# A two-layer mLSTM and mixture-of-experts trunk on one core: token copies made from h, selection by rank, mean square by one-column matmuls

## The chip, the cores and the metric

The kernel runs on one core of a Trainium2 chip. The metric is the device time in microseconds (us) of one execution. A core has TensorE (PE), VectorE (DVE), ScalarE (ACT), GpSimd (POOL) and SyncE (SP), which here only issues DMAs. The engines run at the same time and wait for each other on semaphores; each works off its own instructions in the order in which they are written.

## The reference

Two layers over 272 tokens (16 learned ones and 256 of the input) of width 1024, in float32. Each layer is a mixer and a mixture of experts; the part that matters here is the second, with T = 272:

```python
h = h + hybrid_mixer(rmsnorm(h, norm_mix), w_in, b_if, conv_w, mh_gain, w_out)
t = rmsnorm(h, norm_ffn)                                  # y = h * rsqrt(mean(h*h) + EPS) * g
gl = t @ w_group + b_group                                # 4 groups
gp = softmax(gl);  g_val, g_idx = top_k(gp, 1)            # the group with the largest logit, first of equals
el_sel = (t @ w_router + b_router)[the 4 experts of that group]
top_v, top_i = top_k(el_sel, 2)                           # two experts of four
w = softmax(top_v) * g_val
hid = silu(t @ w_gate[e]) * (t @ w_up[e])                 # 256 wide, for each of the two chosen e of 16
h = h + sum over both e of w * (hid @ w_down[e])
```

After both layers a last RMSNorm.

## The kernel before

h lies transposed, as `h_t`: 128 partitions (features) by 8 blocks `k` by 272 tokens. Tokens are cut in three tiles of 128 (`TT = 3`); the third overlaps the second and holds 16 new tokens.

**Mixer.** 64 weight tiles of 128x1024 stream through a ring of seven buffers. Each is split for the multiplication in float16: ACT makes the high half (`hi_dense`), DVE the low half (`lo_dense`), and PE does three matmuls per block (`dense_step`, through `three`), 24 per tile. Before the first tile the input is normalised: ACT squares h (L681), PE sums the squares over features (`mean_square`), ACT takes logarithm and exponential (`rms`), DVE multiplies (`norm`, L838), ACT and DVE split the product in `x_hi` (`norm_hi`) and `x_lo` (L835). With the first tile PE also computes the mLSTM's gates from the same halves; a long chain on DVE follows on them (from L1004).

**Output tiles.** The last 8 of the 64 tiles, `m` = 0 to 7, are the output projection. DVE adds each result to block `m` of h (L1131, semaphore `h_mixed`). Two tiles behind, `turn_h(l, k)` on PE takes block `k`: three router matmuls with h as the weights (L1342, one for each token tile, 20 logits wide) and the transposes of h to token order (L1353) into the banks `wide`. With the third token tile's second half it waits until the last block.

**Routing.** When all of h is turned, ACT squares the six banks and sums along them (L710), DVE adds the two sums (L1141), POOL raises to the power -1/2 (L542). With that root DVE scales the logits and ACT writes the scaled tokens in float16 (`xn_hi`, L716). DVE selects with `first_max`, twice: the largest, its place counted down, the mask; 16 instructions from the logits to the mask `sel` (L1151 to L1191). PE counts each expert's tokens with triangular matmuls (L1613), DVE turns the counts into places (L1212) and compares them with 64 slots per expert (`pick`, L872, L878). DVE then writes the low halves of the tokens (`xn_low`, L1207). PE gathers the tokens of four experts, a quad, by multiplying `xn_hi` and `xn_lo` with `pick` (L1630, L1389), in all 40 matmuls of 256 columns. `slots_back` turns `pick` and brings the gate weights to the slots (L1413, L1421), and then the experts' matmuls begin (`gate_up`, L1462).

**Experts.** Four quads of two pairs per layer: gate and up matmuls in float32, sigmoid on ACT (L732), `silu` and `gate_hidden` on DVE (L923), a turn (L1433), the down matmuls in split float16, and the combination back into h. ACT and DVE split the down weights between these. The next quad's `pick` and gather are made inside a quad.

The instructions that the order of the program decides are these; no planner stands behind them. The lines of the start on ACT are

```python
for n in range(3):
    hi_dense(0, n)
for l in range(DEPTH):
    rms(l)
    norm_hi(l)
```

Of the kernel before, what the change touches and what calls it, by code (L numbers as in the profile page):

```python
# [29 lines left out]
F16 = mybir.dt.float16  # L30
BF16 = mybir.dt.bfloat16
# [28 lines left out]
R_START = [0, P, T - P]  # L60

# [86 lines left out]
def build(nc, h_in, params, norm_final, dense_w, moe_w, out):  # L148
    with ExitStack() as ctx:
# [44 lines left out]
        squared = norm_flat[:, 0:TT * 512].bitcast(BF16).rearrange("p (i c) -> p i c", i=2 * TT)  # L194
# [19 lines left out]
        ms_tok = sb("ms_tok", [P, 2, TT])  # L214
        rstd_tok = sb("rstd_tok", [P, TT])
        down_count = sb("down_count", [P, EXPERTS])
# [18 lines left out]
        gate_q = sb("gate_q", [P, 2, TT, 4], F16)  # L235
        slot_gate = sb("slot_gate", [P, 2])
# [24 lines left out]
        rt = scratch[:, RT_AT:PICK_AT].rearrange("p (i t e) -> p i t e", i=7, t=TT)  # L261
# [37 lines left out]
        ln_ready = sem("ln_ready")  # L299
        ms_tok_ready = sem("ms_tok_ready")  # L300
        ms_tok_summed = sem("ms_tok_summed")
# [90 lines left out]
        N_CONST = 11  # L392
# [112 lines left out]
        def _(pool):  # L505
# [16 lines left out]
            pool.wait_ge(zeroed, 4)  # L522
# [6 lines left out]
            for l in range(DEPTH):  # L529
# [11 lines left out]
                pool.wait_ge(ms_tok_summed, l + 1)  # L541
                pool.tensor_tensor(rstd_tok[:, :], ms_tok[:, 0, :], half[:, :], ALU.pow).then_inc(rstd_tok_ready, 1)  # L542

        @block.scalar
        def _(act):
# [91 lines left out]
            def spill_rounds(l, first, last):  # L637

                with act.Fori(first, last) as rd:
                    with act.Fori(0, QUADS) as q:  # L640
# [10 lines left out]
                        for p in range(2):  # L651
                            ins = act.activation(sg[:, p, :], acc[p][:, 0:D_EXPERT], ACT.Sigmoid)
# [29 lines left out]
            for n in range(3):  # L682
                hi_dense(0, n)
            for l in range(DEPTH):
# [17 lines left out]
                for m in range(3, KT):  # L702
                    hi_dense(l, HEADS * PER_HEAD + m)


                for side in range(2):
                    for t in range(TT):
                        i = side * TT + t
                        act.wait_ge(h_turned, l * 2 * TT + i + 1)
                        act.activation(squared[:, i, :], wide[side][t], ACT.Square, scale=D ** -0.5,  # L710
                                       accum_out=ms_tok[:, side, t:t + 1]).then_inc(ms_tok_ready, 1)

                act.wait_ge(rstd_tok_ready, l + 1)
                for side in range(2):
                    for t in range(TT):
                        act.activation(xn_hi[:, t, side * 512:(side + 1) * 512], wide[side][t], ACT.Copy,  # L716
                                       scale=rstd_tok[:, t:t + 1]).then_inc(xn_hi_ready, 1)
# [3 lines left out]

                take_gathered(l, l * QUADS, 0, early_ps)
                take_gathered(l, l * QUADS, 1)
                for q in range(QUADS):
                    qd = l * QUADS + q
                    for p in range(2):
# [5 lines left out]
                        act.activation(sg[:, p, :], acc[p][:, 0:D_EXPERT], ACT.Sigmoid).then_inc(sg_ready, 1)  # L732
# [38 lines left out]
        PREP, GATE, HEAD, ROUTE = 5, 6, 14, 32  # L771

        @block.vector
        def _(dve):
# [54 lines left out]
            def norm(i, gain, l=None):  # L829
# [7 lines left out]
                for k in range(KT):  # L837
                    dve.scalar_tensor_tensor(norm_buf[:, k, :], h_t[:, k, :], gain[:, k:k + 1], rstd[:, :],  # L838
                                             ALU.mult, ALU.mult).then_inc(x_ready, 1)
                    if l is not None and k:  # L840
                        low(k - 1)
                if l is not None:
                    low(KT - 1)

# [25 lines left out]
            def place_tokens(four):  # L870

                return dve.tensor_tensor(pick[:, :, :].rearrange("p t (e s) -> p t e s", e=4),  # L872
                                         place[:, :].unsqueeze(1).unsqueeze(1).broadcast_to([P, TT, 4, SLOTS]),
                                         pos1[:, :, four].unsqueeze(3).broadcast_to([P, TT, 4, SLOTS]), ALU.is_equal)
# [866 lines left out]
```

## Time and profile before

| | |
|---|---|
| device time, median of 3 runs | 739.9 us (739.89 to 740.33) |
| profiled execution: time, span | 739.87 us, 737.8 us |
| PE busy | 689.8 us, 93% |
| DVE busy | 457.4 us, 62% |
| ACT busy | 336.3 us, 46% |
| POOL busy | 18.3 us, 2% |
| granted TensorE clock, mean | 0.976 of full speed |
| DMA, mean | 232 GB/s |

The profile records one execution. The span is the time from its first to its last instruction; 2.1 us of the execution's time lie around it. Engines overlap, so busy times don't add up. The granted clock is the share of TensorE's full 2.4 GHz that the chip allows; 0.50 is 1.2 GHz. L with a number is a line of the kernel before, as printed above, except where the changed kernel is named.

### The profile page before, as it was taken

The page shows a single profiled execution, that of the slowest core. Times are in us where ns is not written, and L with a number is a line of the kernel's source. Part 1 is how long each engine was busy: PE and PEld are TensorE (multiplying, and loading weights), DVE is VectorE, ACT ScalarE, POOL GpSimd, SP SyncE. Part 2 cuts the span into 40 slices and gives each one's busy share as a digit, 9 for nine tenths or more (in the row PEclk, how much of TensorE's full clock was granted, in tenths as well). Part 3 has the DMA queues.
Part 4 walks back from the last instruction along what each step waited for, and adds up shares of the span by engine and source line. Part 5 has one row for each costly group of instructions (what it writes and reads, how often), then busy time and mean ns, then how long its engine had stood idle before and what let it go on. Part 6 is the DMA issues. An engine that isn't in the chain of part 4 may idle for free.

```text
span 737.8 us, 12999 instructions
## 1 busy us (share of the span) xinstructions
PE 689.8 (93%) x5278; PEld 490.4 (66%) x5278; DVE 457.4 (62%) x834; ACT 336.3 (46%) x579; POOL 18.3 (2%) x53
## 2 busy tenths in 40 slices
PE   6999999999995999999799999999999959999984
PEld 5688888888785454544467888888888834554532
DVE  6738566474653767756686664747656276757754
ACT  5374343353424462644647433444344164563633
POOL 2010000000000000000001000000000000000000
PEclk9999999999998799999999999999999969999998
DMA  9257849486420299998525494875735009999911
GB/s 342 79 170 267 332 124 409 143 287 209 143 86 1 104 412 409 409 409 340 199 79 166 150 408 137 320 287 189 268 97 190 1 1 362 409 409 409 408 56 59
DMA packets 48160, 171.15 MB, mean 232 GB/s; under 512 B 5472, under 2 KB 6496, under 8 KB 48096
## 3 DMA queue, kind: packets, MB, share of 16 engines
q1 hardware_dynamic: 48096, 170.26, 62.0%
q8 instruction: 45, 0.74, 0.4%
q14 instruction: 19, 0.16, 0.1%
HBM read 169.19 MB, written 1.05 MB: 231 GB/s over the span
## 4 chain that ended last, share of the span: by engine, by line
PE 76%; DVE 10%; issue 7%; ACT 4%; DMA 1%; SPq 0%; POOL 0%; POOLq 0%; ACTq 0%; DVEq 0%
PE acc L1462 15%; PE acc L1300 14%; PE acc L1302 13%; PE acc L1301 13%; PE num L1360 3%; PE num L1580 3%; PE num L1446 3%; DVE raw L867 3%; PE acc L1446 2%; PE b_s L1389 2%; DVE w_lo L805 1%; PE b_t L1389 1%; ACT norm_buf L623 1%; DMA raw<-dense_w 1%; ACT norm_buf L578 1%
## 5 line engine op out<-in xcount | busy, mean ns | idle before, releaser
L1300 PE MATMUL acc<-x_parts,w_hi 128*128 128x272 f16 x896 | 250.6, 280 | 0.3 <-ACT sig_m L614 0.3
L1302 PE MATMUL acc<-x_parts,w_lo 128*128 128x272 f16 x896 | 250.3, 279 | 0.0
L1301 PE MATMUL acc<-x_parts,w_hi 128*128 128x272 f16 x896 | 250.3, 279 | 0.0
L805 DVE SCALAR_TENSOR_TENSOR w_lo<-raw,w_hi 128x1024 f16<-128x1024 f32 x128 | 154.7, 1219 | 40.4 <-ACT w_hi L557 40.1
L557 ACT ACTIVATE w_hi<-raw 128x1024 f16<-128x1024 f32 x128 | 130.1, 1054 | 36.9 <-DMA raw<-dense_w 33.9
L1462 PE MATMUL acc<-m_raw,x_parts 128*64 128x512 f32 x512 | 113.4, 595 | 0.0
L1300 PEld LDWEIGHTS acc<-x_parts,w_hi 128*128 128x128 f16 x896 | 88.1, 98 | 22.8 <-issue 6.7
L1302 PEld LDWEIGHTS acc<-x_parts,w_lo 128*128 128x128 f16 x896 | 87.8, 98 | 16.2
L1301 PEld LDWEIGHTS acc<-x_parts,w_hi 128*128 128x128 f16 x896 | 87.7, 98 | 15.5
L1462 PEld LDWEIGHTS acc<-m_raw,x_parts 128*64 128x64 f32 x512 | 35.4, 137 | 66.8 <-issue 66.6
L867 DVE SCALAR_TENSOR_TENSOR raw<-raw,norm_buf 128x1024 f16<-128x1024 f32 x32 | 37.7, 1221 | 4.7 <-ACT norm_buf L623 4.7
L937 DVE TENSOR_TENSOR h_t<-num,h_t 128x272 f32<-128x272 f32 x64 | 26.8, 439 | 20.1 <-PE num L1360 19.3
L867 DVE SCALAR_TENSOR_TENSOR w_lo<-m_raw,w_hi 128x1024 f16<-128x1024 f32 x32 | 37.0, 1218 | 0.9 <-ACT w_hi L623 0.9
L1300 PE MATMUL acc<-y_hi,w_hi 128*128 128x272 f16 x128 | 35.7, 279 | 1.1 <-issue 1.1
L1065 DVE SCALAR_TENSOR_TENSOR u<-acc,scratch 128x272 f32<-128x272 f32 x16 | 7.0, 438 | 46.9 <-PE acc L1302 46.9
L1302 PE MATMUL acc<-y_hi,w_lo 128*128 128x272 f16 x128 | 35.7, 279 | 0.0
L1301 PE MATMUL acc<-y_lo,w_hi 128*128 128x272 f16 x128 | 35.7, 279 | 0.0
L604 ACT ACTIVATE v_flat<-num,stat 128x256 f32<-128x256 f32 x24 | 9.6, 473 | 56.2 <-DVE stat L1103 56.2
L1360 PE MATMUL num<-v_flat,y_hi 128*128 128x272 f16 x128 | 31.0, 280 | 3.2 <-DVE y_lo L933 2.5
L732 ACT ACTIVATE sig_m<-acc 128x256 f32<-128x256 f32 x16 | 6.1, 384 | 59.0 <-PE acc L1462 59.0
L623 ACT ACTIVATE norm_buf<-raw 128x1024 f16<-128x1024 f32 x32 | 31.9, 1048 | 0.0
L623 ACT ACTIVATE w_hi<-m_raw 128x1024 f16<-128x1024 f32 x32 | 31.1, 1052 | 0.0
(251 smaller groups left out, 875.1 us busy)
## 6 DMA issues: line engine op xcount, KB each, us to landing
m_raw<-moe_w SPq DMA_DIRECT2D x160, 512.0 KB, 11.2
raw<-dense_w SPq DMA_DIRECT2D x128, 512.0 KB, 4.6
raw<-moe_w SPq DMA_DIRECT2D x32, 512.0 KB, 15.2
h_t<-h_in SPq DMA_DIRECT2D x4, 272.0 KB, 3.3
out_t<-norm_buf SPq DMA_DIRECT2D x8, 128.0 KB, 2.1
prm_all<-params SPq DMA_DIRECT2D x1, 293.0 KB, 5.6
fin_gain<-norm_final SPq DMA_DIRECT2D x1, 4.0 KB, 4.2
```

What stands on the lines that cost most here:

```text
L557: act.activation(w_hi[:, slot, :], raw[:, raw_slot(n), :], ACT.Copy, scale=W_SCALE).then_inc(hi_done, 1)
L623: act.activation(down_hi[p][:, i, :], down_slot(p, i), ACT.Copy, scale=W_SCALE)\
L805: dve.scalar_tensor_tensor(w_lo[:, slot, :], raw[:, raw_slot(n), :], W_SCALE, w_hi[:, slot, :], ALU.mult, ALU.subtract).then_inc(lo_done, 1)
L867: dve.scalar_tensor_tensor(down_lo[p][:, i, :], down_slot(p, i), W_SCALE, down_hi[p][:, i, :], ALU.mult, ALU.subtract).then_inc(down_split, 1)
L937: return dve.tensor_tensor(h_t[:, m, :], num[:, (m + 2) % 3, 0:T], h_t[:, m, :], ALU.add)
L1300: pe.matmul(dst, hi, rhi, start=first, stop=False)
L1301: pe.matmul(dst, hi, rlo, start=False, stop=False)
L1302: return pe.matmul(dst, lo, rhi, start=False, stop=last)
L1360: mm = pe.matmul(num[:, (m + 2) % 3, 0:T], part[:, p, m * P:(m + 1) * P], back[:, p, :], start=(p == 0 and part is ys_hi), stop=(p == 1 an ...
L1389: mm = pe.matmul(bank[:, k % 2 * 4 * SLOTS:(k % 2 + 1) * 4 * SLOTS], part[:, t, k * P:(k + 1) * P], pick[:, t, :], start=(i == 0), stop=(i ...
L1446: mm = pe.matmul(y_ps(p, dh)[rows, :], hid_part[:, p, f, rows], w[:, f * 2 + e, dh * 512:(dh + 1) * 512], start=(f == 0 and part == 0), st ...
L1462: mm = pe.matmul(acc[p][e * SLOTS:(e + 1) * SLOTS, :], xg[:, k, at:at + SLOTS], gu_slot(p, kp * 2 + e)[:, k % 2 * 512:(k % 2 + 1) * 512], ...
```

## The change

Four things, all of them in both layers save the first.

1. **Start of layer 0.** ACT and DVE no longer do three weight tiles ahead of the first norm. `hi_dense` 0, 1, 2 stand inside `norm_hi`, before blocks 0, 3 and 6; `lo_dense` 0 behind the first low half and 1 and 2 behind the last. On PE tile 0's steps run two blocks behind the gates' steps.
2. **Mean square.** ACT squares each block of h as it is mixed (`square_h`, into `norm_buf`). `turn_h` has three more matmuls, the squares as weights (128x128, float32) and one column of `mean` as the moving side; the sum lands in `misc`. ACT takes logarithm and exponential of three columns. The six Squares, DVE's sum and POOL's power are gone. `turn_h` now runs one tile behind, and the last but one stands in the middle of the last tile's matmuls.
3. **Token copies.** `tokens_hi` and `tokens_low` write the float16 copies from h times 8, not from the normalised h, in three pieces of 512, 384 and 128 columns, as soon as the blocks are turned. The root is brought to the slots as a third column of `gate_q` and applied there, as the scale of the sigmoid, of `silu` and in the gates.
4. **Selection by rank.** In each set of four logits DVE counts for each member how many are larger, plus how many earlier ones are equal (`wins`, `ties`); the group is the one of rank 0, the experts are those of rank under 1.5. The weights of the gates are worked out behind the placing. `turn_slots` of a layer's first quad moves into the first pair's matmuls. Placing is two instructions by token tiles, then the low one.

```diff
             def norm_hi(l):
                 for k in range(KT):
+                    if l == 0 and k % 3 == 0:
+                        hi_dense(0, k // 3)
                     act.wait_ge(x_ready, l * KT + k + 1)
                     act.activation(x_hi[:, k, :], norm_buf[:, k, :], ACT.Copy).then_inc(x_hi_ready, 1)
...
-            for n in range(3):
-                hi_dense(0, n)
             for l in range(DEPTH):
                 rms(l)
                 norm_hi(l)
...
+                def square_h(k):
+
+                    act.wait_ge(h_mixed, l * KT + k + 1)
+                    act.activation(norm_buf[:, k, :], h_t[:, k, :], ACT.Square).then_inc(sq_tok_ready, 1)
+
+                def tokens_hi(piece, t):
+
+                    n_tiles = len(TILE_AT[l])
+                    side, a, b = PIECES[piece]
+                    act.wait_ge(h_turned, tiles_before(l) * len(PIECES) + piece * n_tiles + t + 1)
+                    if piece == 0:
+                        act.wait_ge(tiles_done, l * DENSE + HEADS * PER_HEAD + RING - TT + t + 1)
+                    act.activation(xn_hi[:, t, a:b], wide[side][t][:, a - side * 512:b - side * 512], ACT.Copy,
+                                   scale=X_SCALE).then_inc(xn_hi_ready, 1)
...
+                square_h(KT - 1)
+                act.wait_ge(ms_tok_ready, l + 1)
+                tok = rstd_tok[:, 0:len(TILE_AT[l])]
+                act.activation(tok, misc[:, MS_AT:MS_AT + len(TILE_AT[l])], ACT.Ln, bias=eps[:, 0:1])\
+                   .then_inc(ln_tok_ready, 1)
+                act.wait_ge(ln_tok_ready, l + 1)
+                act.activation(tok, tok, ACT.Exp, scale=-0.5).then_inc(rstd_tok_ready, 1)
...
-                        act.activation(sg[:, p, :], acc[p][:, 0:D_EXPERT], ACT.Sigmoid).then_inc(sg_ready, 1)
+                        act.wait_ge(slot_gate_ready, (qd + 1) * 2)
+                        act.activation(sg[:, p, :], acc[p][:, 0:D_EXPERT], ACT.Sigmoid, scale=slot_gate[:, p, 1:2])\
+                           .then_inc(sg_ready, 1)
...
+                    if m == KT - 1:
+                        for t in range(1, n_tiles):
+                            tokens_low(0, t)
+                        tokens_low(1, 0)
                     dve.wait_ge(tiles_done, l * DENSE + n + 1)
                     dve.scalar_tensor_tensor(h_t[:, m, :], acc[n % 2][:, 0:T], UNSCALE, h_t[:, m, :],
                                              ALU.mult, ALU.add).then_inc(h_mixed, 1)
+                    if m == KT - 2:
+                        tokens_low(0, 0)
+                for t in range(1, n_tiles):
+                    tokens_low(1, t)
...
+                r.step(dve.tensor_tensor(ties[:, 0:sets, :, :], other, own, ALU.is_equal))
+                r.step(dve.tensor_tensor(wins[:, 0:sets, :, 0:PER_GROUP], other, own, ALU.is_gt))
+                r.settle()
+                then(dve.tensor_tensor(wins[:, 0:sets, :, PER_GROUP:], ties[:, 0:sets, :, :],
+                                       earlier[:, :, :].unsqueeze(1).broadcast_to(square), ALU.mult))
+                then(dve.tensor_reduce(order.rearrange("p t (s e) -> p (t s) e", e=PER_GROUP), wins[:, 0:sets, :, :],
+                                       AX.X, ALU.add))
...
+                pe.wait_ge(sq_tok_ready, l * KT + k + 1)
+                for t, at in enumerate(TILE_AT[l]):
+                    mm = pe.matmul(misc[:, MS_AT + t:MS_AT + t + 1], norm_buf[:, k, at:at + P], mean[:, 0:1],
+                                   start=False, stop=(k == KT - 1), skip_group_check=True)
...
-                for m in range(2, KT):
+                for m in range(2, KT - 1):
                     pe.wait_ge(h_mixed, l * KT + m - 1)
                     dense(l, HEADS * PER_HEAD + m, y_hi, y_lo)
-                    turn_h(l, m - 2)
+                    if m == 2:
+                        turn_h(l, 0)
+                    turn_h(l, m - 1)
+                pe.wait_ge(h_mixed, l * KT + KT - 2)
+                dense(l, HEADS * PER_HEAD + KT - 1, y_hi, y_lo, range(KT // 2))
                 turn_h(l, KT - 2)
+                dense(l, HEADS * PER_HEAD + KT - 1, y_hi, y_lo, range(KT // 2, KT))
                 turn_h(l, KT - 1)
```

What stands in a row on ACT at the program's start, behind the squares of h; `w_hi<-raw` is `hi_dense`, the two `v_flat` rows are the logarithm and the exponential of `rms`, `x_parts` is `x_hi`. Before:

```order
L557 ACTIVATE w_hi<-raw 128x1024 [waits raw_landed6]
L557 ACTIVATE w_hi<-raw 128x1024 [waits raw_landed0]
L557 ACTIVATE w_hi<-raw 128x1024 [waits raw_landed1]
L562 ACTIVATE v_flat<-misc,eps 128x272 [waits ms_ready]
L564 ACTIVATE v_flat<-v_flat 128x272 [waits ln_ready]
L569 ACTIVATE x_parts<-norm_buf 128x272 [waits x_ready] x8
```

And in the changed kernel:

```order
L588 ACTIVATE v_flat<-misc,eps 128x272 [waits ms_ready]
L590 ACTIVATE v_flat<-v_flat 128x272 [waits ln_ready]
L583 ACTIVATE w_hi<-raw 128x1024 [waits raw_landed6]
L597 ACTIVATE x_parts<-norm_buf 128x272 [waits x_ready] x3
L583 ACTIVATE w_hi<-raw 128x1024 [waits raw_landed0]
L597 ACTIVATE x_parts<-norm_buf 128x272 [waits x_ready] x3
L583 ACTIVATE w_hi<-raw 128x1024 [waits raw_landed1]
L597 ACTIVATE x_parts<-norm_buf 128x272 [waits x_ready] x2
```

Logarithm and exponential moved ahead of the three weight tiles, and these among the `x_hi`.

On PE behind the last dense matmul of layer 0's output projection, up to the first matmul of the counts (`misc<-sel`), before:

```order
L1302 MATMUL acc<-y_hi,w_lo 128x272
L1342 MATMUL misc<-route_w,h_t 128x20 [waits h_mixed]
L1342 MATMUL misc<-route_w,h_t 128x20 x2
L1353 MATMUL b_s<-ident,h_t 128x128
L1353 MATMUL b_t<-ident,h_t 128x128
...
L1342 MATMUL misc<-route_w,h_t 128x20 [waits h_mixed]
L1342 MATMUL misc<-route_w,h_t 128x20 x2
L1353 MATMUL b_s<-ident,h_t 128x128
L1353 MATMUL b_t<-ident,h_t 128x128
L1353 MATMUL acc<-ident,h_t 128x128 x4
L1613 MATMUL misc<-sel,before 128x16 [waits sel_ready]
```

And in the changed kernel, from the same place:

```order
L1388 MATMUL acc<-y_hi,w_lo 128x272
L1427 MATMUL misc<-route_w,h_t 128x20 [waits h_mixed]
L1427 MATMUL misc<-route_w,h_t 128x20 x2
L1434 MATMUL misc<-mean,norm_buf 128x1 [waits sq_tok_ready]
L1434 MATMUL misc<-mean,norm_buf 128x1 x2
L1445 MATMUL b_s<-ident,h_t 128x128 [waits xn_lo_ready]
L1445 MATMUL b_t<-ident,h_t 128x128
L1445 MATMUL acc<-ident,h_t 128x128
L1721 MATMUL misc<-sel,before 128x16 [waits sel_ready]
```

Three turns stood behind the last dense matmul (the middle one is left out above), one stands there now; the one-column matmuls are new in each turn, and the third token tile's transposes were four at once.

## Rows read from the trace of the kernel before

**Rows 1.** PE's waits over the span: for whom, us in total, times, longest us.

```profile
PE misc L1613 <- DVE sel L1191: 12.6, 2, 6.3
PE misc L1300 <- DVE x_parts L835: 5.7, 2, 5.5
```

**Rows 2.** Timeline of ACT at the start: start us, us, what [idle before <-releaser].

```profile
9.55 1.06 ACT L557 ACTIVATE w_hi<-raw 128x1024 f16<-128x1024 f32 x1 [2.37 <-DMA raw<-dense_w]
...
13.06 0.47 ACT L562 ACTIVATE v_flat<-misc,eps 128x272 f32<-128x272 f32 x1
13.56 0.43 ACT L564 ACTIVATE v_flat<-v_flat 128x272 f32<-128x272 f32 x1
```

**Rows 3.** Timeline of PE at the start.

```profile
4.25 4.40 PE L1295 MATMUL misc<-norm_buf,mean 128*128 128x272 f32 x16
...
15.91 0.39 PE L1300 MATMUL misc<-x_parts,gate_hi 128*36 128x272 f16 x1 [5.48 <-DVE x_parts L835]
...
22.69 0.29 PE L1300 MATMUL misc<-x_parts,gate_hi 128*36 128x272 f16 x1
...
23.60 0.29 PE L1300 MATMUL misc<-x_parts,gate_hi 128*36 128x272 f16 x1
```

**Rows 4.** Timeline of DVE at the start.

```profile
10.64 3.77 DVE L805 SCALAR_TENSOR_TENSOR w_lo<-raw,w_hi 128x1024 f16<-128x1024 f32 x3 [1.67 <-ACT w_hi L557]
14.33 0.91 DVE L838 SCALAR_TENSOR_TENSOR norm_buf<-h_t,prm_all,v_flat 128x272 f32<-128x272 f32 x2
15.32 0.44 DVE L835 TENSOR_TENSOR x_parts<-norm_buf,x_parts 128x272 f16<-128x272 f32 x1
...
24.16 0.49 DVE L1004 TENSOR_SCALAR sig_m<-misc,prm_all 4x272 f32<-4x272 f32 x1 [3.21 <-PE misc L1302]
```

**Rows 5.** Timeline of PE around the routing of layer 0.

```profile
225.24 0.74 PE L1342 MATMUL misc<-route_w,h_t 128*128 128x20 f32 x6
225.83 0.31 PE L1353 MATMUL b_s<-ident,h_t 128*128 128x128 f32 x1
...
226.08 0.28 PE L1300 MATMUL acc<-y_hi,w_hi 128*128 128x272 f16 x1
...
228.86 0.74 PE L1342 MATMUL misc<-route_w,h_t 128*128 128x20 f32 x6
...
239.99 1.03 PE L1630 MATMUL acc<-scratch,w_hi 128*128 128x256 f16 x4 [1.29 <-DVE scratch L872]
...
249.39 1.94 PE L1462 MATMUL acc<-m_raw,x_parts 128*64 128x512 f32 x8
```

**Rows 6.** Timeline of DVE in the routing of layer 0.

```profile
229.06 0.44 DVE L1131 SCALAR_TENSOR_TENSOR h_t<-acc,h_t 128x272 f32<-128x272 f32 x1 [3.18 <-PE acc L1302]
...
234.48 0.22 DVE L1151 TENSOR_TENSOR lg<-misc,rstd_tok 128x60 f32<-128x60 f32 x1 [0.96 <-POOL rstd_tok L542]
...
238.03 0.21 DVE L1191 TENSOR_TENSOR sel<-scratch 128x48 f16<-128x48 f32 x1
...
238.98 0.96 DVE L872 TENSOR_TENSOR scratch<-place,pos 128x768 f16<-128x768 f32 x1
239.97 0.42 DVE L878 TENSOR_TENSOR scratch<-place,pos 32x256 f16<-32x256 f32 x1
```

**Rows 7.** Windows: stretch, its us, busy us (instructions) by engine, granted clock, DMA share, GB/s.

```profile
15.90:19.00 3.10, 3.09 (x12) 1.13 (x12) 3.10 (x9) 1.72 (x4) 0.00 (x0) 0.50 1.00 400
...
242.70:247.40 4.70, 4.63 (x22) 3.17 (x23) 4.26 (x16) 1.68 (x4) 0.00 (x0) 0.50 0.02 3
247.40:249.40 2.00, 2.00 (x31) 1.71 (x29) 0.49 (x4) 1.37 (x4) 0.00 (x0) 0.92 0.00 0
```

**Rows 8.** Timeline of PE: the gate weights' two-column matmuls.

```profile
248.66 0.44 PE L1413 MATMUL misc<-gate_q,scratch 128*128 128x2 f16 x12
```

**Rows 9.** Timelines of PE and DVE in the first quad.

```profile
266.39 0.44 PE L1433 MATMUL num<-ident,sig_c 128*128 128x128 f32 x2
...
265.52 0.48 DVE L923 SCALAR_TENSOR_TENSOR sig_c<-acc,slot_gate,sig_m 128x256 f32<-128x256 f32 x1
```

More of the change, by code:

```diff
@@ L60, with tiles_before @@
 R_START = [0, P, T - P]
+FIRST = [0] * DEPTH
+TILE_AT = [R_START if first == 0 else list(range(first, T, P)) for first in FIRST]
+def tiles_before(l):
+    return sum(len(TILE_AT[i]) for i in range(l))
+X_SCALE = 8.0
+PIECES = [(0, 0, 512), (1, 512, 896), (1, 896, D)]
 NEW_ROWS = slice(P - 32, P)
@@ new lines, in _ @@
+                for m in range(3, KT - 1):
+                    hi_dense(l, HEADS * PER_HEAD + m)
+                act.preload_act_table_set("natural_log_exp_and_others")
+                square_h(0)
+                hi_dense(l, HEADS * PER_HEAD + KT - 1)
+                for k in range(1, KT - TT):
+                    square_h(k)
+                for t in range(TT):
+                    if t < len(TILE_AT[l]):
+                        tokens_hi(0, t)
+                    if t < TT - 1:
+                        square_h(KT - TT + t)
@@ L718, in _ @@
+                for t in range(len(TILE_AT[l])):
+                    tokens_hi(2, t)
+                take_gathered(l, l * QUADS, 0, early_ps)
                 act.wait_ge(exp_in_ready, l + 1)
@@ L841, in norm @@
                         low(k - 1)
+                    if l == 0 and k == 1:
+                        lo_dense(0, 0)
                 if l is not None:
                     low(KT - 1)
+                if l == 0:
+                    lo_dense(0, 1)
+                    lo_dense(0, 2)
             def pick_g(l):
@@ L989, in _ @@
             split_gates(0)
-            for n in range(3):
-                lo_dense(0, n)
             for l in range(DEPTH):
@@ new lines, in cells @@
+                def cells(x):
+                    return x[:, 0:n_tiles, :]
+                log, order = cells(lg), cells(rank)
+                gl, el = log[:, :, 0:N_GROUPS], log[:, :, N_GROUPS:]
+                group_order, order_e = order[:, :, 0:N_GROUPS], order[:, :, N_GROUPS:]
+                first_e, second_e, both = (cells(x) for x in weight_t)
+                group_once, group = (cells(x) for x in group_t)
+                gates = cells(gate_n)
+                dve.wait_ge(logits_ready, l + 1)
@@ L1471, in spill_rounds @@
                         it = rd * QUADS + q
+                        high, low = token_parts(l)
                         with pe.Fori(0, KP) as kp:
@@ L1535, in _ @@
                         gates.then_inc(gates_ready, 1)
+                    if k == lag:
+                        pe.wait_ge(lo_done, l * DENSE + 1)
+                    if k >= lag:
+                        mm = dense_step(0, k - lag, x_hi, x_lo)
+                for k in range(KT - lag, KT):
                     mm = dense_step(0, k, x_hi, x_lo)
@@ L1623, in _ @@
-                pe.wait_ge(xn_hi_ready, l * 2 * TT + TT)
-                for parts in (HIGH, LOW):
-                    if parts is LOW:
+                high, low = token_parts(l)
+                if n_tiles == TT:
+                    pe.wait_ge(picked, l * QUADS * 2 + 1)
+                else:
+                    pe.wait_ge(pick_ready_q, l * QUADS + 1)
+                pe.wait_ge(xn_hi_ready, tiles_before(l) * len(PIECES) + n_tiles)
+                for parts in (high, low):
+                    if parts is low:
```

321 lines of the change are left out of this document (172 added, 149 removed).

## The prediction

> **What bounds the kernel now.** I read first who waited for whom on TensorE (PE) [rows 1]: in 737.8 us PE has two kinds of long wait. It waits 5.5 us once, at the start, for the first low half of the normalised input, and 6.3 us in each layer for the expert selection `sel`. Nothing else of its waits is over 1.4 us, and by the table PE is busy for 93% of the span, so time comes only from those waits and from what PE itself executes. Then I read both places engine by engine in order of time.
>
> *Start.* PE has summed the mean square at 4.25 + 4.40 = 8.65 us [rows 3]. ScalarE (ACT) takes the logarithm only at 13.06 [rows 2], since three `hi_dense` stand ahead of it, each behind a weight tile's DMA. VectorE (DVE) does three `lo_dense` of 1.25 us, then the norm from 14.33 and the first low half at 15.32 [rows 4]. PE starts at 15.91 and DVE gets the finished gates at 24.16 [rows 3, 4].
>
> *Routing* (layer 0, layer 1 is alike: the same 6.3 us twice [rows 1]). PE ends the last dense tile at 228.86, which I call T, and still has three `turn_h` to do [rows 5]. DVE starts the logits at 234.48 (T+5.6), ends `sel` at 238.03+0.21 = 238.24 (T+9.4), places the slots from 238.98 [rows 6]; PE gathers from 239.99 and starts the experts at 249.39 (T+20.5) [rows 5]. Between T and T+5.6 lie the last turns, three Squares with sums on ACT, a sum on DVE and a power on GpSimd.
>
> **Start, term by term.** The logarithm moves to 8.7, so the root is there 0.47+0.43 later [rows 2] at 9.6. The first tile's DMA lands at 9.55 [rows 2]; `hi_dense(0)` (1.06) now stands before the first `x_hi`, which ends at about 11.0, and the first low half at 11.5 instead of 15.76. DVE then has to do eight norms (0.42 apart), eight low halves (0.35 apart) and all three `lo_dense` (1.25 each, from 3.77 for three [rows 4]): 6.2+3.8 = 10.0 us from 9.6, plus about 1.3 us of waiting for the `hi_dense` that lie between the `x_hi`. DVE is free at 20.9. The sum of work is unchanged; what goes is the wait for DMA. PE: steps cost 0.91 us at full clock (22.69 to 23.60 [rows 3]) and the first ones more, for the granted clock was 0.50 from 15.9 to 19.0 [rows 7]; its last gate step can end between 19.0 (clock up throughout) and 20.8 (as before). So DVE's 20.9 takes the place of 24.16: **-3.3 us**. From there the gate chain, the decays and the dense tiles are the same instructions in the same order. If the low clock lasts longer for PE, -2.4; if DVE waits less, -3.6.
>
> **Output tiles, what is added on PE.** Each `turn_h` gets three matmuls with `norm_buf` (float32, 128 columns) as weights and one moving column. The trace has none. The nearest row is the router's: the same weights, 20 moving columns, three matmuls as six instructions from 225.24 to 225.83, 0.59 us, 0.098 each [rows 5]. Below it stand the two-column float16 matmuls, twelve in 0.44 us, at most 0.037 each [rows 8]. I take 0.59 per turn, because the weights are what both float32 forms share. PE is busy without a gap here, so nothing hides it.
> For this the Trainium skill has two rules, on the page "TensorE: Matmul & The Clock Gate". Its section "Back-to-back issue gap" puts a matmul of 1 to 64 columns at a floor of about 25 ns; by that, six would cost 0.15 us, an estimate from the page. The router's 98 ns at 20 columns speak against it for float32. The page's section "Weight-path perf modes" says that the fast weight load is off for FP32, which goes with the row.
>
> Up to its last dense tile PE now does: seven one-column groups, 7 x 0.59 = 4.1; turn 5, 226.08-225.24 = 0.84; turn 6, 0.84, with three more transposes of 0.125 = 0.4 (the third token tile's, which were done in the last turn). T moves by **+6.2 us**. The squares (0.43 each, as the 272-column activation of [rows 2]), the table load and the scaled copies lie on ACT, which has one `hi_dense` per tile; the low copies lie on DVE. Both fit into tiles of over 4 us. The tight one is the low copy of piece 1, tile 0, on DVE ahead of the last h update: its high half can start about 1.2 us before the new T and both halves take about 1.1, so it is done by the time that tile 7 lands. Without that cover every 0.1 us of it is 0.1 us on the path.
>
> **Behind T.** h is updated from T+0.2 to T+0.64 [rows 6]; ACT squares it to T+1.1 while PE does the last router matmuls to T+1.28; one-column matmuls to T+1.87, ready at T+2.0. Ln and Exp of three columns: less than 0.47 each [rows 2], more than nothing; I take DVE's price for 60 elements, 0.22 [rows 6], so with the hops the logits start at T+2.5 instead of T+5.6. Selection: two ops as before (0.25 apart), two of 240 elements and one product of 240 (between 0.22 for 60 and 0.44 for 272 elements [rows 6]: 0.40), one reduction of 480 (between 0.44 for 272 and 0.95 for 768: 0.66), the group and `sel` (0.21 each): 2.9 with the hops, where it was 3.76. `sel` at T+5.4. To the first placing 238.98-238.24 = 0.74 as before; the first placing is now 512 elements, 0.69, not 0.96; PE gathers from T+6.9 (it was T+11.1). Nothing stands between the parts of the gather any more, as the copies of h are long there.
> The gather is 40 matmuls. With the clock at 0.50 (1.2 GHz) 22 took 4.63 us, 0.21 each [rows 7]; at 2.4 GHz I take half, 0.105. After PE took up work the low level lasted from 3.1 us (start, 15.9 to 19.0) to 7.4 us (239.99 to 247.4) [rows 5, 7]. I take 5.0 us: 24 at 0.21 and 16 at 0.105, 6.7 us; ends 5.8 and 7.9. The gather ends at T+13.6, and the slots' turn, 249.39-248.66 = 0.73 [rows 5, 8], now stands inside the first pair's matmuls and is still paid: T+14.3, against 20.5: **-6.2 us**.
> So the routing gives back what the output tiles cost: **0.0 us per layer**, -1.0 to +1.2 by the clock.
>
> **In the expert loop** the sigmoid and `silu` take a scale by partition, and the placing is three instructions. At a pair's second half `gate_hidden` ends at 265.52+0.48 = 266.00, and PE turns it at 266.39 [rows 9], behind work of its own. The added DVE time (placing one instruction more, about 0.15; silu 0.06, the difference between the 0.42 and 0.48 forms) is covered by 0.39. If this cover went, 0.1 us in each of 8 quads would be 0.8 us. I put it at nothing. The SyncE queue is unchanged; its loads only start earlier by what their buffers do.
>
> **Sum.** 739.87 (this execution, whose span is 737.8, 2.1 lie around it; the median is 739.90) -3.3 + 2 x 0.0 = 736.6 us.
>
> **Rivals.**
> 1. *The clock does not fall behind T.* PE was without work for 6.3 us [rows 1], now for about 3 (T+2.3 to T+5.4) and 1.0, with the position matmuls between. Then 40 x 0.105 = 4.2 instead of 6.7, 2.5 a layer: 731.6. Against it: little work lies between T+2.3 and T+6.9. Chance 0.12, for one or both layers.
> 2. *One-column matmuls are cheap.* If columns, not weights, set the price, a turn costs at most six times 0.037 [rows 8], 0.22 instead of 0.59, and eight turns 3.0 less a layer: 730.6. For it: the moving columns are what the instruction streams. Against it: the router's price at 20 columns. Chance 0.06. The floor of the page named above is this rival.
> 3. *Slower: the one-column matmuls don't overlap their weight loads.* A weight load has nothing to hide behind with one column. If an instruction cost 0.2 us, twice the router's, the eight turns would cost 8 x 0.6 = 4.8 more a layer and the kernel 746. The point of balance is 3.3/16 = 0.2 us more per turn, 0.8 instead of 0.59. For it: the weights must be loaded for one column only; against it: the router's 20 columns hide no more. Chance 0.07.
> 4. *The start doesn't gain.* The `hi_dense` and `lo_dense` put between hold up the norm as much as the DMA did, or PE, which begins in short bursts, keeps its low clock to the end of tile 0 (two steps, 12 matmuls, took 3.1 us at 0.50 [rows 7]; eight take 12.4 from 11.5, to 23.9): 739.6. Chance 0.10.
> 5. *The last h update comes late*, through the low copy ahead of it, or other small waits in the new order: about 1 us a layer, 738.6. Chance 0.10.
>
> **Numbers.** The forecast has 0.55, its own range 734 to 738.6. The range for all reaches into rivals 1 and 5: 732.3 to 739.0. No change means within 0.2%, 1.5 us, about what a measurement of this kernel tells. Faster: forecast, 1, 2 and part of 5: 0.75. Same: 4 and the rest of 5 and of the forecast's edge: 0.16. Slower: 3 and a bit: 0.09.
>
> **What would show it.** Start: ACT's logarithm at 8.7, DVE's first gate op at 20.9, the first low half at 11.5. Output tiles: 4.3 us from one tile to the next instead of 3.6, six one-column instructions in 0.59. Behind the last dense tile: logits 2.5 us after it, `sel` 5.4, gather 6.9, experts at 13.6; granted clock 0.50 in the first part of the gather. PE's two waits for `sel` 3.0 instead of 6.3. No power on GpSimd in the routing. In the expert loop PE turns `hid` without a wait, as before. I am wrong if the one-column groups are far from 0.59, if the clock differs, or if PE waits for squares between tiles.

## The result, and the profile after

| kernel | us, median (runs) | beside the kernel before |
|---|---|---|
| before | 740.33 (739.89 to 742.0, 5 runs) | |
| changed | 746.03 (744.9 to 748.47, 5 runs) | 1.0085, 95% interval 1.007 to 1.0101 |

The change made the kernel 0.85% slower; the forecast was 736.6 and its range ended at 739.0. The profiled execution of the changed kernel took 748.47 us with a span of 746.4; against the 739.87 of before that is 8.6 us, and the steps below add up to it. This execution is the slowest of its five, 2.4 us above their median.

**Start.** DVE at the start of the changed kernel; it answers to [rows 4]:

```profile
10.27 0.92 DVE L888 SCALAR_TENSOR_TENSOR norm_buf<-h_t,prm_all,v_flat 128x272 f32<-128x272 f32 x2 [1.58 <-ACT v_flat L590]
11.54 0.44 DVE L885 TENSOR_TENSOR x_parts<-norm_buf,x_parts 128x272 f16<-128x272 f32 x1 [0.35 <-ACT x_parts L597]
...
18.62 2.35 DVE L855 SCALAR_TENSOR_TENSOR w_lo<-raw,w_hi 128x1024 f16<-128x1024 f32 x2
22.19 0.49 DVE L1073 TENSOR_SCALAR sig_m<-misc,prm_all 4x272 f32<-4x272 f32 x1 [1.22 <-PE misc L1388]
```

DVE was free at 18.62 + 2.35 = 20.97 as forecast, then waited 1.22 us for PE's gates: 22.19 against 24.16, -1.97 (-1.88 at the later table load, which I use in the sums). PE's windows there (stretch, its us, busy by engine, then clock):

```profile
12.00:14.00 2.00, 0.57 (x4) 0.29 (x5) 2.00 (x4) 0.44 (x2) 0.00 (x0) 0.86 1.02 418
14.00:16.00 2.00, 2.00 (x9) 0.80 (x9) 1.77 (x5) 1.58 (x3) 0.00 (x0) 0.50 1.04 375
...
18.00:20.00 2.00, 2.00 (x9) 0.74 (x8) 2.00 (x4) 2.00 (x3) 0.00 (x0) 0.50 0.00 0
```

**Output tiles.** The updates of h on DVE in layer 0, third to last; before, they lay 18.53 us apart (210.53 to 229.06, the last in [rows 6]):

```profile
208.65 0.44 DVE L1216 SCALAR_TENSOR_TENSOR h_t<-acc,h_t 128x272 f32<-128x272 f32 x1 [0.46 <-PE acc L1388]
216.34 0.44 DVE L1216 SCALAR_TENSOR_TENSOR h_t<-acc,h_t 128x272 f32<-128x272 f32 x1 [6.12 <-PE acc L1388]
220.74 0.44 DVE L1216 SCALAR_TENSOR_TENSOR h_t<-acc,h_t 128x272 f32<-128x272 f32 x1 [2.83 <-PE acc L1388]
...
235.56 0.44 DVE L1216 SCALAR_TENSOR_TENSOR h_t<-acc,h_t 128x272 f32<-128x272 f32 x1 [0.75 <-PE acc L1388]
```

Now 26.91 us: 8.38 more, where 6.2 was forecast. In layer 1 it is 25.23 (575.70 to 600.93), 6.70 more. The difference is the first step, 7.69 against 6.02: in layer 0 the dense steps behind the first two turns ran at the lower clock (0.50 from 212 to 214 us). One turn of PE, and what follows the last one (answers to [rows 5]):

```profile
229.23 0.74 PE L1427 MATMUL misc<-route_w,h_t 128*128 128x20 f32 x6
229.82 0.81 PE L1434 MATMUL misc<-mean,norm_buf 128*128 128x1 f32 x6
230.49 0.31 PE L1445 MATMUL b_s<-ident,h_t 128*128 128x128 f32 x1
...
240.94 0.20 PE L1721 MATMUL misc<-sel,before 128*128 128x16 f16 x1 [3.00 <-DVE sel L1274]
...
242.38 1.04 PE L1742 MATMUL acc<-scratch,w_hi 128*128 128x256 f16 x4 [1.03 <-DVE scratch L927]
...
248.84 1.51 PE L1559 MATMUL acc<-m_raw,x_parts 128*64 128x512 f32 x6
```

A one-column group takes 230.49 - 229.82 = 0.67 us (forecast 0.59). With T = 235.36 the gather starts at T+7.0 and the experts at T+13.5. DVE behind T (answers to [rows 6]):

```profile
238.19 0.22 DVE L1253 TENSOR_TENSOR lg<-misc,rstd_tok 128x60 f32<-128x60 f32 x1 [1.14 <-ACT rstd_tok L763]
...
240.68 0.21 DVE L1274 SCALAR_TENSOR_TENSOR sel<-scratch 128x48 f16<-128x48 f32 x1
```

Logits T+2.8, `sel` ready T+5.5. PE's waits (answers to [rows 1]) show the 12.6 us for `sel` halved, and second a wait that was not in my list at all, "issue", for which the profile has no releaser:

```profile
PE misc L1721 <- DVE sel L1274: 6.0, 2, 3.0
PE acc L1420 <- issue: 5.6, 1, 5.6
```

**Layer boundary.** The wait stands at the first keep-clock matmuls of layer 1 (`keep_clock`: matmuls whose result nobody reads, run while PE has nothing else to do, so that its clock stays up). First before, then changed:

```profile
372.59 2.05 PE L1334 MATMUL acc<-mean 128*128 128x128 f32 x16 [1.24 <-issue]
```

```profile
378.96 3.53 PE L1420 MATMUL acc<-mean 128*128 128x128 f32 x16 [5.64 <-issue]
```

4.40 us more of idling, and then 1.48 more for the same 16 rows, as the clock had fallen to 0.50 (1.2 GHz) while PE idled. DVE had the first low half ready at 376.3. Just ahead, the combine of layer 0's last quad (365.1 to 368.4) ran at the lower clock, 1.6 us more. In all this boundary grew by 7.26 us.

**The sum**, by points on ACT and DVE that both traces have: start -1.88, layer 0 up to the last quad +2.23, boundary +7.26, layer 1 up to its last quad +0.14, end +0.85: +8.6.

### The profile page after: what moved, and what is told of

Read it like the earlier page. It is cut to its first block, busy times and chain, and to the rows that moved or that the text cites. A ratio compares the mean times of both kernels' runs of the same rounds, so it can differ in the third digit from the quotient of the medians.

```text
span 746.4 us, 13223 instructions
## 1 busy us (share of the span) xinstructions
PE 705.8 (95%) x5374; PEld 504.1 (68%) x5374; DVE 458.4 (61%) x844; ACT 335.7 (45%) x581; POOL 16.9 (2%) x53
## 4 chain that ended last, share of the span: by engine, by line
PE 85%; DVE 8%; ACT 4%; issue 2%; DVEq 0%; POOL 0%; ACTq 0%; POOLq 0%
PE acc L1386 15%; PE acc L1559 15%; PE acc L1387 15%; PE acc L1388 15%; PE num L1452 4%; PE num L1683 3%; PE num L1543 3%; DVE raw L922 3%; PE misc L1381 2%; PE acc L1543 2%; PE misc L1434 1%; PE misc L1427 1%; PE b_s L1485 1%; PE b_t L1485 1%; ACT norm_buf L651 1%
## 5 line engine op out<-in xcount | busy, mean ns | idle before, releaser
L781 ACT ACTIVATE sig_m<-acc,slot_gate 128x256 f32<-128x256 f32 x16 | 7.6, 473 | 58.8 <-PE acc L1559 58.8
L1452 PE MATMUL num<-v_flat,y_lo 128*128 128x272 f16 x128 | 31.9, 286 | 0.0
```

Of the source, the lines that this page charges most:

```text
L1452: mm = pe.matmul(num[:, (m + 2) % 3, 0:T], part[:, p, m * P:(m + 1) * P], back[:, p, :], start=(p == 0 and part is ys_hi), stop=(p == 1 an ...
```

## The experiments

Theory A: the 4.4 us are instruction fetch. At a layer's end PE waits for the number of rounds and jumps over the body of `spill_rounds`, which is never executed here. In the compiled program the jump passes 320 of PE's instructions (the expectations say 330, with the labels that are dropped from it). The change put 95 instructions ahead of it and left it and the body alone. The Trainium skill says on its page "Runtime: NRT & Kernel Launch", section "Instruction fetch mechanics", that an engine's instructions come in blocks of 256, one behind the other, and that a taken branch whose target lies outside a window of two pages has to wait for the target page. Rivals: the wait is for the rounds, which DVE now computes later, or for their registers; or it is left by the one-column matmuls. Theory B: the other surplus is TensorE's clock, which two turns in a row let fall.

**1. Empty branch bodies, changed kernel and kernel before.**

```diff
                 with pe.If(last > first):
-                    spill_rounds(l, first, last)
+                    pe.nop()
```

(The program that runs is otherwise the same; it could no longer serve more tokens per expert than fit a round.)

> The changed kernel, with TensorE's never-taken branch body at the end of each layer reduced to one empty instruction; the wait for the number of rounds, its register loads, the comparison and the branch itself stay. Theory A (TensorE waits for its own instructions because the jump over the body lands outside what it has fetched): the idle time ahead of the keep-clock matmuls of layer 1, 5.6 us in the changed kernel, falls to at most the 1.2 us of the kernel before, and the time to 741 to 742 us. Rival 1 (the wait is for the rounds, which VectorE now works out later, or for the register loads): 5.6 us and 746 us stay. Rival 2 (it is left over from the one-column matmuls): the same, 746 us.

> The kernel before with the same empty body. Theory A: its jump lands within what has been fetched already, so that the 1.2 us ahead of the keep-clock matmuls stay or fall a little and the time is 739 to 740.5 us. Beside the run with the empty body of the changed kernel it gives the effect of the change alone, which should be +1 to +2 us by the clock stretches and the start. Rivals: 740 us as well.

Measured: 739.14 us (ratio 0.9991, 0.9976 to 1.0005) and 737.61 (0.9967, 0.9955 to 0.9978), beside 739.87. The idle time is 1.08 us in the one and 1.09 in the other. The rounds, the registers, the branch and the one-column matmuls are all still there, so these rivals fall. Both times lie below the expected ranges, by 1.9 and 1.4 us: both kernels gained more than the wait, on which more at the end. Beside each other they give what the change costs when no code has to be fetched behind a branch: 739.14 - 737.61 = +1.5 us, as expected for this pair, where the forecast had -3.3.

**2. The same wait made in the kernel before**, by a longer body that nothing executes:

```diff
                     spill_rounds(l, first, last)
+                    for _ in range(128):
+                        pe.matmul(acc[1][:, 0:P], ident_h[:, :], ident_h[:, :], ...)
```

> The kernel before, with 128 more matmuls (256 machine instructions) in the body that is never executed; nothing that runs is changed. Theory A: the jump is now 586 instructions long instead of 330, lands beyond what has been fetched, and the idle time ahead of the keep-clock matmuls of layer 1 grows from 1.2 to about 5.6 us; the time becomes 744 to 745 us. Every rival (the rounds, the register loads, the one-column matmuls, the clock): 740 us, nothing executed differs.

Measured: 745.47 us, ratio 1.0081 (1.0066 to 1.0096):

```profile
376.72 3.79 PE L1334 MATMUL acc<-mean 128*128 128x128 f32 x16 [5.70 <-issue]
```

Code that never runs made this kernel as slow as the change did. The queue that loads PE's code shows the wait too. One of its packets starts inside the wait and PE goes on 2.5 us later: at 374.2 here (PE from 376.72), at 376.4 in the changed kernel (from 378.96). In the kernel before and in the two with empty bodies no such packet lies in the short wait.

**3. Where the border lies.** The same edit with `range(32)` and `range(24)`, one execution each.

> The kernel before with 64 machine instructions more in the never-executed body. By theory A with blocks of 256 instructions counted from the program's start, the target moves from place 187 to about 251 of the same block, and the wait ahead of the keep-clock matmuls stays at 1.2 us (a target 96 further, in the block after it, should give 5.6). In layer 1 the branch moves so that its target lies in the next block instead of the one after it: one instruction packet fewer while the output is stored, and 4.4 us instead of 5.2 for the stores. Rival (the length of the jump decides): 1.2 to 5.6 us, somewhere between.

> The kernel before with 48 machine instructions more in the never-executed body (64 more gave 5.6 us of idle time ahead of the keep-clock matmuls, none more 1.2). From the run with bf16 squares, whose target lies 47 instructions further than here before and where the wait came after 6 of the 16 keep-clock rows: the border of the next block lies 61 instructions, give or take 2, behind the target of the kernel before. So here the idle time ahead of the keep-clock matmuls stays 1.2 us and a second one of about 3.4 us comes in the midst of them, after 6 rows. Rival (the length of the jump decides): one idle time of between 1.2 and 5.6 us ahead of all 16.

With 64 more the wait was 5.59 us, not 1.2: the first expectation missed, since counting from the program's start is off by an unknown offset. (So the expectations count places otherwise: their branch at 208 or 40 is 228 or 60 here, their target at 187 is 197.) Then the kernel with bf16 squares (5 below) showed a wait in the midst of the 16 rows, and from it the border was placed for the second. Measured with 48 more:

```profile
373.00 0.82 PE L1334 MATMUL acc<-mean 128*128 128x128 f32 x5 [1.21 <-issue]
377.36 2.50 PE L1334 MATMUL acc<-mean 128*128 128x128 f32 x11 [3.53 <-issue]
```

Five rows, then 3.53 us (expected: six, 3.4). Each row is two instructions, a weight load and a matmul, so the border lies about 59 behind the target of the kernel before. Counted from it:

| kernel | branch: place in its block | target: block, place | idle before the 16 rows, us |
|---|---|---|---|
| before | 133 | next, 197 | 1.24 |
| before + 48 | 133 | next, 245 | 1.21, and 3.53 after 5 rows |
| before + 64 | 133 | next but one, 5 | 5.59 |
| before + 256 | 133 | next but one, 197 | 5.70 |
| changed | 228 | next but one, 36 | 5.64 |

So the length of the jump doesn't decide (the changed kernel's is that of before) but the border between. With the rule of the Trainium skill named ahead of item 1 these five rows agree: 1.2 us with the target in the next block, 5.6 to 5.7 in the one after it. Item 8 has a case that doesn't.

**4. The start alone**, on the kernel before: the parts of the change in `norm_hi`, in `norm` and in PE's first steps only. One thing differs: the three `hi_dense` stand behind the `x_hi` of blocks 0, 3 and 6, not before them as in the change.

> The kernel before with the start part of the change alone (the three first weight tiles split behind the norm, dense step 0 two steps behind the gate steps). Theory: VectorE's and ScalarE's start moves as in the changed kernel, but TensorE's steps between 14 and 20 us run at the lower clock there, so that 1.9 of the forecast 3.3 us are left and the time is 738.2 to 738.7 us. The forecast on record would give 736.6 to 737. Rival (the clock at the start is chance and the change has lost its gain elsewhere): 737 or 740 us.

Measured: 737.18 us, ratio 0.9965 (0.9951 to 0.998), 2.7 us faster, where 738.2 to 738.7 was expected; the rival by which the low clock at the start is chance came. The clock is 1.00 all the way from 12 to 22 us:

```profile
14.00:16.00 2.00, 1.76 (x13) 0.74 (x12) 1.77 (x6) 1.80 (x4) 0.00 (x0) 1.00 0.99 377
```

```profile
21.18 0.48 DVE L1007 TENSOR_SCALAR sig_m<-misc,prm_all 4x272 f32<-4x272 f32 x1
```

In the seven other profiled runs with this part DVE's first gate op came between 20.24 and 21.09. These seven have the start as the change has it, so the forecast 20.9 holds for it, and the 22.19 of the changed kernel was that one execution's.

**5. Output tiles: turns apart, and cheaper groups.** The first puts turn 1 into the middle of tile 3, so that turns 0 and 1 are no longer back to back. The second writes the squares in bf16.

```diff
-                    dense(l, HEADS * PER_HEAD + m, y_hi, y_lo)
-                    if m == 2:
-                        turn_h(l, 0)
-                    turn_h(l, m - 1)
+                    if m == 3:
+                        dense(l, HEADS * PER_HEAD + m, y_hi, y_lo, range(KT // 2))
+                        turn_h(l, 1)
+                        dense(l, HEADS * PER_HEAD + m, y_hi, y_lo, range(KT // 2, KT))
+                    else:
+                        dense(l, HEADS * PER_HEAD + m, y_hi, y_lo)
+                    turn_h(l, m - 1 if m > 2 else 0)
```

```diff
-                act.activation(norm_buf[:, k, :], h_t[:, k, :], ACT.Square)
+                act.activation(squares_b[k], h_t[:, k, :], ACT.Square)
-                               norm_buf[:, k, at:at + P], mean[:, 0:1], ...)
+                               squares_b[k][:, at:at + P], mean_b[:, 0:1], ...)
```

> The changed kernel with the second of the two turns that followed each other (208.45 to 211.7 in layer 0) moved into the middle of output tile 3; the same instructions otherwise, and the same number of them ahead of the branch. Theory B (two turns in a row let TensorE's clock fall to 1.2 GHz and the dense steps behind them pay 1.7 us): the distance from the third to the last h update becomes 25.2 us in both layers instead of 26.9 and 25.2, no dense step runs at the lower clock there, and the median falls by 2 to 3 us to 743 to 744. Rival (the fall comes at a fixed moment, whatever the order): 26.9 stays in one layer at least, 746 us. The 5.6 us ahead of the keep-clock matmuls stay by theory A, as the branch has not moved.

> The changed kernel with the squares written in bf16 and multiplied with a bf16 column, so that a one-column group is three passes instead of six; the precision of the mean square is lower, all else is computed as before. Theory (the group costs its fp32 weight loads): it falls from 0.67 to 0.3 us, which over the eight turns brings the last h update 2.5 to 3 us earlier in each layer. The 48 machine instructions fewer per layer move the branch from place 208 to place 160 of its block of 256 and its target from the block after next into the next one: by theory A the 5.6 us fall to 1.2 and the keep-clock matmuls stay at full clock. In all 746 - 5.5 - 5.9 = 734 to 736 us. Rival to A (the wait belongs to the rounds or the registers): 5.6 us stay, 740 us. Rival to the price (a group costs its issue, not its loads): 0.55 or more stays, 740 us.

Turns apart: 745.03 us, ratio 1.0069 (1.0055 to 1.0082), about 1 us less than the changed kernel, where 2 to 3 were expected; the intervals overlap. In its trace the third to last update take 25.23 us in both layers, the wait at the boundary is 5.64 as expected. bf16, where 734 to 736 was expected: 733.27 us, ratio 0.9915 (0.9903 to 0.9928), with this group and this boundary:

```profile
212.32 0.21 PE L1437 MATMUL misc<-mean_b,norm_buf 128*128 128x1 bf16 x3
212.39 0.53 PE L1448 MATMUL num<-ident,h_t 128*128 128x128 f32 x3
...
365.57 0.94 PE L1423 MATMUL acc<-mean 128*128 128x128 f32 x6 [1.22 <-issue]
369.86 2.50 PE L1423 MATMUL acc<-mean 128*128 128x128 f32 x10 [3.35 <-issue]
```

A group falls from 0.67 us to 0.07 (0.3 expected), three matmuls at 23 ns, where fp32 has six at 112 ns; third to last update 21.07 us. PE's weight loads of a group take 0.75 us in fp32 and 0.23 in bf16, which fits the theory that they set the price; but type and number of instructions changed together, so this is not shown apart. Rival 2's low price exists here only outside fp32: the page "TensorE: Matmul & The Clock Gate" of the Trainium skill with its floor of about 25 ns (section "Back-to-back issue gap") agrees with the bf16 row and not with the fp32 one. The boundary wait was expected to go; it was split instead, as the target now lay 12 instructions ahead of a border.

**6. The clock held in the wait for `sel`.**

```diff
+                for _ in range(44):
+                    pe.matmul(acc[1][:, 0:P], ident_h[:, :], ident_h[:, :], ...)
                 pe.wait_ge(sel_ready, l + 1)
```

> The changed kernel with 44 f16 matmuls of 128 columns in TensorE's wait for the choice of experts, in both layers (2.6 us in a wait of 2.7 to 3.0). Theory B: the counting matmuls and the first pass of the gather then run at 2.4 GHz instead of 1.2, and gate_up of quad 0 starts 1.2 to 2 us sooner after the last h update than the 13.55 us of the changed kernel. Their 88 machine instructions carry the branch over a border of a block, to place 40, with its target in the next block: by theory A the 5.6 us fall to 1.2. In all 746 - 5.9 - 3 = 737 us, 736 to 739. Rival (the gather is bound by what it waits for, not by the clock): 740 us.

Measured: 735.12 us, ratio 0.9934 (0.9922 to 0.9947), 0.9 us below the expected range. The first gather rows show full clock (0.61 us for what took 1.04 above), and the experts start at 244.15, T+12.0 instead of T+13.5:

```profile
234.58 2.62 PE L1720 MATMUL acc<-ident_h 128*128 128x128 f16 x44
237.75 0.18 PE L1725 MATMUL misc<-sel,before 128*128 128x16 f16 x1 [0.55 <-DVE sel L1274]
...
239.16 0.61 PE L1746 MATMUL acc<-scratch,w_hi 128*128 128x256 f16 x4 [1.03 <-DVE scratch L927]
```

The boundary wait is 1.31 us, with the branch at 60 and the target in the next block. So 10.9 us were gained where 9 had been expected. In this execution the combine of layer 0 kept its clock too, which was 1.6 us in the changed kernel; no run shows whether that is due to the held clock.

**7. The changed kernel whole, the branch moved by empty instructions** (`for _ in range(64 if l == 0 else 0): pe.nop(hint='pad', nofuse=True)`, ahead of the wait for `sel`).

> The changed kernel, whole, with 64 empty instructions in TensorE's wait for the choice of experts of layer 0 (2.9 us of idle time there). They do nothing but carry the branch at the end of layer 0 from late in one block of 256 instructions to early in the next, so that its target lies in the next block and not in the one after it. Theory A: the idle time ahead of the keep-clock matmuls falls from 5.6 to 1.2 us, their clock stays up (2.05 instead of 3.5 us), and the time is 746 - 6 = 740 us, 739 to 741. Rivals (rounds, registers, one-column matmuls as the cause): 746 us.

Measured: 741.82 us, ratio 1.0038 (1.0023 to 1.0053); 1.31 us of idling at the boundary and 2.05 for the 16 rows. That is 4.2 us off the changed kernel, less than the 6 expected: the 64 instructions took about 4 us, so that PE came to `sel` 1.0 us late, and the stores at the end took 5.61 us instead of 4.38 (last section).

**8. All together.** bf16 squares, turns apart, held clock, and 64 empty instructions in the unexecuted body of layer 0, so that both branches have their target in the next block.

> The changed kernel with bf16 squares, the second turn in the midst of output tile 3, 44 f16 matmuls in the wait for the choice of experts in both layers, and 64 empty instructions in the never-executed body of layer 0, chosen so that both branches have their target in the next block. Theory: from the 733.3 us with bf16 squares, less the 4.8 us that its layer boundary still lost by instruction fetch, less 1.5 us per layer of held clock: 725.5 us, 724 to 727. If the parts don't add up (theory B wrong about the turns or the held clock): 728 to 729.

Measured: 730.8 us, ratio 0.9866 (0.9841 to 0.9891), above both what was expected and its rival, with a wait of 5.52 us at the boundary although the target was in the next block. By the rule of the Trainium skill (page "Runtime: NRT & Kernel Launch", section "Instruction fetch mechanics") such a target lies inside the two pages; PE waited all the same, and the measurement decides. The branch lay 12 instructions behind a border. 14 more f16 matmuls ahead of the early gather carry it to 40:

> The run with all parts together, with 14 more f16 matmuls per layer in TensorE's wait of 1.0 us ahead of the early gather. They carry the branch of layer 0 from 11 instructions behind the border of a block to 39 behind it, the target lying in the next block as before. If the 5.5 us there came from that nearness (the next block is fetched only once its predecessor is entered, and the branch came 11 instructions after that), the idle time ahead of the keep-clock matmuls falls to 1.2 to 1.3 us as with 35 and 59 instructions, the clock of the keep-clock matmuls stays up, and the time is 730.8 - 5.3 = 725.5 us, 724 to 727. Rival (the block of the target is missing for another reason, as the longer body): 5.5 us and 731 us stay.

Measured: 724.63 us (723.5 to 725.94, 5 runs), ratio 0.9789 (0.9775 to 0.9802) beside 740.1:

```profile
365.57 2.05 PE L1423 MATMUL acc<-mean 128*128 128x128 f32 x16 [1.32 <-issue]
```

With the branch 12 instructions behind the border PE waited, with 36, 40 and 60 it didn't. The likely reading is that a block is there when needed only if its predecessor was entered early enough; one of the six runs with 12 took only 725.65 us, as if it had just been in time, but it has no trace. When a block is requested no run shows, and the 28 instructions moved the target too. This kernel is 2.1% faster than the one before and 21.4 us faster than the changed one.

## Why the prediction was wrong

**Start, -3.3 us: right.** Logarithm 9.29 (8.7 said; the last piece of h lands later), first low half ends 11.98 (11.5), DVE free 20.97 (20.9). In this one execution PE's low clock took 1.3 us back and left -1.97, beyond the -2.4 I had given for that case; timed in item 4, nearly the same part gives -2.7.

**One-column group 0.59: too low by 0.08**, the columns fewer but the instruction no cheaper. For eight turns that is 0.6 us a layer. Rival 3 named 746 us, which is what came, but by luck: it rests on a price of 0.2 us per instruction; it is 0.11, and its point of balance (0.8 per turn) was not reached.

**T moves by +6.2: +6.70 where the clock held, +8.38 where it fell** behind the two turns in a row. I had put the clock into the start and the tail but not here. With the turns in a row and fp32 groups it fell in four of eight layers profiled, with the turns apart in none of six. But four of these six have the bf16 squares as well, and with bf16 squares and the turns in a row it fell in neither of two. So only two layers test the order alone, and the timed gain of 1 us in item 5 is inside the noise: that the two turns in a row are the cause is not shown.

**Behind T, -6.2: right**, -6.16 in layer 0 and -6.57 in layer 1, taken at the first sigmoid, behind the slots' turn; the places forecast were 2.5, 5.4, 6.9 and 13.6, measured 2.8, 5.5, 7.0 and 13.5. The slots cost 0.74 later.

**Expert loop, nothing: right**, 29.6 us per quad in both.

**The step that failed is the sum**, "-3.3 + 2 x 0.0", in two places. First, it takes what stands outside the two edited stages as unchanged and has no term for where PE's later code comes to lie. That was +4.4 us of fetch and +1.5 of clock lost in it (shown by items 1, 2 and 7, and in the kernel before by code that doesn't run). Empty bodies gave the changed kernel 6.9 us and the one before 2.3, so 4.6 us, about half of what lies between the forecast and the result, are this.

Second, "0.0 us per layer" is wrong without any fetch. In the traces of the two kernels with empty bodies the start is -4.1, layer 0 +4.4 and layer 1 +2.2. In place of 0.0 these traces show the dearer group (0.6 per layer), 1.7 us of low clock behind the first two turns of each layer, and 1.7 in layer 0's combine; 0.4 us of layer 0 are left over. The forecast had no term for these two falls of the clock. [rows 1] list waits of before by engine; the 1.24 us of "issue" at the same place were below the length at which I stopped reading. Without this wait the changed kernel is about level with the kernel before as it stands (739.14 with empty bodies, 741.82 with the empty instructions, whose own cost is 1.0 and 1.2 us), and 1.5 us slower than the kernel before without its own.

**What stays open:** the combine at the end of layer 0 ran at the lower clock in four of eight profiled kernels with the new routing and in none of the six with the old one, for 1.4 to 1.6 us. Whether the change causes this or only shifts a phase was not tried apart.

## What to carry to other kernels

A change that adds instructions on an engine moves all its later code. Where that engine takes a branch, even one that only skips code, read the "issue" wait behind it and count where branch and target lie; padding unexecuted code by a few dozen instructions, up or down, is a cheap test, and keeping the skipped body short was the cure here. To price such a wait compare both kernels without it, not only the changed one. A one-column matmul cost 112 ns per instruction in fp32, no less than one of 20 columns, and 23 ns in bf16. And an engine's wait is a place for clock-keeping matmuls: here 44 in a wait of 3 us gave 1.5 us back behind it.

## What the runs showed that I had not expected

In these 14 traces the last stores of SyncE take longer, the more of PE's code is fetched meanwhile. At the kernel's end PE takes its second branch while SyncE stores the output. The eight stores took 3.81 us in the two kernels with empty bodies, with no packet of the instruction queue that carries PE's code in that stretch; 4.38 to 4.90 in seven kernels with one packet; 5.04 to 5.91 in five with two, the kernel before among them:

```profile
730.63 5.20 SPq L500 DMA_DIRECT2D out_t<-norm_buf  x8
```

```profile
729.79 3.81 SPq L500 DMA_DIRECT2D out_t<-norm_buf  x8
```

The second is the kernel before with empty bodies. So the kernel before seems to pay for a badly placed target too, 1.4 us at its end. The run with 64 more instructions in the unexecuted bodies (item 3) moved that target into the next block and was expected to bring the stores from 5.2 to 4.4 us; they took 4.45. An empty instruction of PE is not free either: 64 took 4.0 to 4.1 us, 62 to 64 ns each, about as much as an f16 matmul of 128 columns at full clock (2.62 us for 44, 60 ns).
